# State products on 32 rows or 32 columns of the array, two tiles in turn in the first loop

### What is the reference?

```python
# 32 groups x 16 channels, each group one 64-dim complex state; L = 16 meta + 512 positions
bu_r = jnp.einsum('blgc,gpc->blgp', uf, bbar_r)
bu_i = jnp.einsum('blgc,gpc->blgp', uf, bbar_i)
...
_, _, xs_r, xs_i = lax.associative_scan(combine, (a_r, a_i, bu_r, bu_i), axis=1)
y = (jnp.einsum('blgp,gcp->blgc', xs_r, c_re.astype(jnp.float32))
     - jnp.einsum('blgp,gcp->blgc', xs_i, c_im.astype(jnp.float32))
     + d_skip.astype(jnp.float32) * uf)
```

### Which lines change?

The input product now takes only the tile's 32 rows of B and u (32 rows of the array), so the zero-padded block and ScalarE's copies into it are gone. The output product takes only the tile's 32 columns of C, and writes 32 rows of PSUM. In the first loop both are issued for two tiles in turn, on odd or even steps: the two inputs go to different PSUM pairs, the two outputs to different rows of one bank, and one ScalarE instruction reads both outputs. The state tile in SBUF is doubled. As the first loop's odd inputs take PSUM pair 1, attention's logits, transposes and products alternate between the two banks of pair 0 rather than between pairs 0 and 1. In the second half tiles are issued one at a time.

```diff
+        inputs_of_two = lambda i: [((kind, 0, i + k), (2 - k, a)) for a, kind in enumerate(("bu_re", "bu_im")) for k in range(2)]
+        turn = lambda n: (0, n % 2) if hf == 0 else "turn"
...
-        xs = [temp[:, 6 * W0 + a * HALF:6 * W0 + (a + 1) * HALF] for a in range(2)]
+        xs = [[temp[:, at + a * HALF:at + (a + 1) * HALF] for a in range(2)] for at in (6 * W0, T_LOOP + SLOT)]
...
-            def b_times_u(hf, i):
-                drained(pe, ("u", hf, i // 4))
-                pe.wait_ge(b_chunk_ready, hf * NT + i + 1)
+            def b_times_u(hf, *tiles):
+                for i in tiles:
+                    drained(pe, ("u", hf, i // 4))
                 for a, kind in enumerate(("bu_re", "bu_im")):
-                    name = (kind, hf, i)
-                    vacant(pe, name)
-                    pe.matmul(pair(name)[:, 0:WIDTH[hf]], b_chunk[:, i % 4, a, :], uT[hf][:, i // 4, :],
-                              start=True, stop=True).then_inc(full_sem(name), 1)
-
-            def c_times_x(hf, i):
-                name = ("y", hf, i)
+                    for i in tiles:
+                        vacant(pe, (kind, hf, i))
+                    for i in tiles:
+                        name, q = (kind, hf, i), slice(32 * (i % 4), 32 * (i % 4) + 32)
+                        pe.matmul(pair(name)[:, 0:WIDTH[hf]], bT[q, a, i // 4, :], uT[hf][q, i // 4, :],
+                                  start=True, stop=True).then_inc(full_sem(name), 1)
+
+            def c_times_x(hf, *tiles):
+                name = ("y", hf, tiles[0])
                 vacant(pe, name)
-                y, c = pair(name)[:, 0:HALF], i - i % 4
-                pe.wait_ge(state_ready, hf * NT + i + 1)
-                four = [cd[:, a, c:c + 4, :].rearrange("p a b -> p (a b)") for a in range(2)]
-                pe.matmul(y, four[0], xs[0], start=True, stop=False)
-                pe.matmul(y, four[1], xs[1], start=False, stop=True).then_inc(full_sem(name), 1)
+                pe.wait_ge(state_ready, hf * NT + tiles[-1] + 1)
+                for a in range(2):
+                    for i in tiles:
+                        q = slice(32 * (i % 4), 32 * (i % 4) + 32)
+                        mm = pe.matmul(pair(name)[q, 0:HALF], cd[:, a, i, :], xs[i % 2][a], start=(a == 0), stop=(a == 1))
+                mm.then_inc(full_sem(name), 1)
...
-                        if hf == 0:
-                            c_times_x(0, i - 1)
+                        if hf == 0 and i % 2 == 0:
+                            c_times_x(0, i - 2, i - 1)
                         gate_part(hf, i - 1, 3)
-                    if hf == 0 and i + 1 < NT:
-                        b_times_u(0, i + 1)
+                    if hf == 0 and i % 2 and i + 1 < NT:
+                        b_times_u(0, i + 1, i + 2)
...
-            def set_b_chunk(i):
-                q = slice(32 * (i % 4), 32 * (i % 4) + 32)
-                ac.activation(b_chunk[q, i % 4], bT[q, :, i // 4, :], ACT.Copy).then_inc(b_chunk_ready, 1)
...
-                        if hf == 0:
-                            evac_y(0, i - 1)
-                        elif i < NT:
+                        if hf == 0 and i % 2 == 0:
+                            evac_y(0, i - 2, tiles=2)
+                        if hf and i < NT:
                             scale_prob(*heads[hf][i])
```

More of the change, by code:

```diff
@@ L133, in hybrid_program @@
         inputs_of = lambda h, i: [(("bu_re", h, i), (2, 0)), (("bu_im", h, i), (2, 1))]
+        inputs_of_two = lambda i: [((kind, 0, i + k), (2 - k, a)) for a, kind in enumerate(("bu_re", "bu_im")) for k in range(2)]
         output_of = lambda h, i: [(("y", h, i), (3, 1))]
+        turn = lambda n: (0, n % 2) if hf == 0 else "turn"
         if hf == 0:
-            order += inputs_of(0, 0)
+            order += inputs_of_two(0)
         for i in range(NT + 1):
             if i < NT:
-                order += [(("S",) + heads[hf][i], "turn")]
+                order += [(("S",) + heads[hf][i], turn(max(3 * i - 2, 0)))]
             if i >= 1:
-                order += [(("PT",) + heads[hf][i - 1], "turn"), (("O",) + heads[hf][i - 1], "turn")]
-                order += output_of(0, i - 1) if hf == 0 else []
+                order += [(("PT",) + heads[hf][i - 1], turn(3 * i - 1 if i < NT else 3 * i - 2)),
+                          (("O",) + heads[hf][i - 1], turn(3 * i if i < NT else 3 * i - 1))]
+                order += output_of(0, i - 2) if hf == 0 and i % 2 == 0 else []
                 order += [(("gate", hf, i - 1), (3, 0))]
-            if hf == 0 and i + 1 < NT:
-                order += inputs_of(0, i + 1)
+            if hf == 0 and i % 2 and i + 1 < NT:
+                order += inputs_of_two(i + 1)
         a, b = TILES[hf]
@@ L279, in hybrid_program @@
         y_real = [[temp[:, (2 + 2 * b + a) * W0:(3 + 2 * b + a) * W0] for a in range(2)] for b in range(2)]
-        xs = [temp[:, 6 * W0 + a * HALF:6 * W0 + (a + 1) * HALF] for a in range(2)]
+        xs = [[temp[:, at + a * HALF:at + (a + 1) * HALF] for a in range(2)] for at in (6 * W0, T_LOOP + SLOT)]
         h_tile = [temp[:, k * D:(k + 1) * D] for k in range(2)]
         hn_tile = [temp[:, (2 + k) * D:(3 + k) * D] for k in range(2)]
-        b_chunk = temp[:, T_LOOP + SLOT:T_LOOP + 2 * SLOT].rearrange("p (q a s) -> p q a s", q=4, a=2)
         query_out = [temp[:, k * HALF:(k + 1) * HALF] for k in range(2)]
@@ L329, in hybrid_program @@
         ring2_landed = [sem(f"ring2_landed{i}") for i in range(3)]
-        q_head_ready, b_zeroed, b_chunk_ready = sem("q_head_ready"), sem("b_zeroed"), sem("b_chunk_ready")
+        q_head_ready = sem("q_head_ready")
         ring3_landed = [sem(f"ring3_landed{i}") for i in range(4)]
@@ L631, in state @@
                 chain(pool.tensor_tensor(pb, yi, sx, ALU.mult))
-                if n >= 1:
-                    filled(pool, ("y", (n - 1) // NT, (n - 1) % NT))
-                chain(pool.tensor_tensor(xs[0], pa, pb, ALU.subtract))
+                if n >= 2:
+                    filled(pool, ("y", 0, i - 2 - i % 2) if hf == 0 else ("y", 0, NT - 2) if i < 2 else ("y", 1, i - 2))
+                chain(pool.tensor_tensor(xs[i % 2][0], pa, pb, ALU.subtract))
                 pool.tensor_tensor(pa, yr, sx, ALU.mult)
                 chain(pool.tensor_tensor(pb, yi, cx, ALU.mult))
-                pool.tensor_tensor(xs[1], pa, pb, ALU.add).then_inc(state_ready, 1)
+                pool.tensor_tensor(xs[i % 2][1], pa, pb, ALU.add).then_inc(state_ready, 1)
             def find_lists(hf):
@@ L818, in mixer @@
                 if hf == 0:
-                    b_times_u(0, 0)
+                    b_times_u(0, 0, 1)
                 for i in range(NT + 1):
@@ L1085, in first_operands, with evac_y @@
                     set_q_head(*heads[hf][i])
-                if hf == 0:
[L1087 to L1097, removed]
+            def evac_y(hf, i, tiles=1):
                 name, q, c = ("y", hf, i), 32 * (i % 4), i // 4
@@ L1102, in evac_y @@
                 dst = y_hold[c % 2] if hf else zT[:, c, :]
-                ac.activation(dst[q:q + 32, :], pair(name)[q:q + 32, 0:HALF], ACT.Copy).then_inc(free_sem(name), 1)
+                ac.activation(dst[q:q + 32 * tiles, :], pair(name)[q:q + 32 * tiles, 0:HALF], ACT.Copy).then_inc(free_sem(name), 1)
             def gelu_z(hf):
@@ L1130, in mixer @@
                             set_q_head(*heads[hf][i + 2])
-                        if hf == 0 and i + 4 < NT:
-                            next_b_chunk(i + 4)
                     if i >= 1:
@@ L1155, in mixer @@
                     evac_u(1, 0)
-                    for n in range(NT, NT + 4):
-                        next_b_chunk(n)
                     gelu_z(0)
@@ L1160, in mixer @@
                     evac_u(1, 2)
-                    next_b_chunk(NT + 4)
                     evac_u(1, 3)
-                    next_b_chunk(NT + 5)
-                    next_b_chunk(NT + 6)
                     evac_y(1, 0)
@@ L1177, in mixer @@
                         evac_y(1, c + 1)
-                        next_b_chunk(NT + c + 7)
                 if hf == 0:
@@ L1181, in mixer @@
                         evac_y(1, c)
-                        if c == 9:
-                            next_b_chunk(2 * NT - 1)
                 for i in TILES[hf]:
@@ L1417, in _ @@
             first_features(4)
-            dve.memset(temp[:, T_LOOP + SLOT:T_LOOP + 2 * SLOT], 0.0).then_inc(b_zeroed, 1)
             dve.wait_ge(consts_ready, 1)
@@ L1502, in add_skip @@
             def add_skip(hf, c):
-                for i in range(4 * c, 4 * c + 4):
+                for i in range(4 * c, 4 * c + 4, 1 if hf else 2):
                     drained(dve, ("y", hf, i))
```

### Where does the old version spend its time?

One profiled execution on the slowest core, in us unless ns is written; L12 is line 12 of the kernel. 1 busy time (PEld: TensorE's weight loads), 2 busy tenths in 40 slices (PEclk: granted clock), 3 DMA queues, 4 the chain that ended last, 5 costly groups with the idle time before them and its releaser, 6 DMA issues.

```text
span 1732.1 us, 20488 instructions
## 1 busy us (share of the span) xinstructions
PE 1623.2 (94%) x6590; PEld 1159.6 (67%) x6590; DVE 1187.1 (69%) x2625; ACT 343.7 (20%) x783; POOL 879.3 (51%) x1117
## 2 busy tenths in 40 slices
PE   7989999899599989988799999999999999999998
PEld 5668886687477748877356666666666666666664
DVE  5656499478664467889766667667566666767666
ACT  3244431221244101278100000001000000000001
POOL 5856467358654155800564445455455445544442
PEclk9999999999799989999899999999999999999999
DMA  6422244344898974300799999999999999999997
GB/s 210 122 73 73 69 126 146 110 147 136 306 341 290 338 264 134 122 0 0 282 394 406 409 409 408 409 409 399 408 409 409 409 409 409 409 409 407 409 406 276
DMA packets 139099, 489.47 MB, mean 283 GB/s; under 512 B 16496, under 2 KB 17008, under 8 KB 138880
## 3 DMA queue, kind: packets, MB, share of 16 engines
q0 software_dynamic: 73728, 268.47, 39.8%
q1 hardware_dynamic: 65280, 219.85, 34.8%
HBM read 483.53 MB, written 4.72 MB: 282 GB/s over the span
## 4 chain that ended last, share of the span: by engine, by line
DMA 39%; PE 35%; DVE 12%; POOL 6%; issue 5%; ACT 2%; DVEq 0%; SPq 0%; POOLq 0%; ACTq 0%
DMA ring<-in_expert_v,chosen 24%; PE pair L717 14%; DMA ring<-in_expert_rows,chosen 13%; PE pair L729 5%; PE pair L1005 3%; DVE ring L1464 3%; POOL ring L686 3%; DVE ring L1461 2%; PE pair L1021 2%; DVE temp L1701 2%; PE pair L764 1%; PE pair L996 1%; DMA temp<-in_expert_v 1%; PE pair L750 1%; PE pair L810 1%
## 5 line engine op out<-in xcount | busy, mean ns | idle before, releaser
L686 POOL DMA_INDIRECT ring<-in_expert_rows,chosen x256 | 287.9, 1125 | 359.1 <-DVE ring L1461 315.4
L1005 PE MATMUL pair<-temp,hnT 128*128 128x512 f32 x984 | 448.6, 599 | 13.3 <-DVE hnT L1340 9.2
L1464 DVE SCALAR_TENSOR_TENSOR ring<-ring,chosen 128x1024 f32<-128x1024 f32 x256 | 328.9, 1285 | 161.5 <-DMA ring<-in_expert_v,chosen 157.0
L996 PE MATMUL pair<-hnT,temp 128*128 128x256 f32 x1904 | 430.4, 379 | 0.0
L996 PEld LDWEIGHTS pair<-hnT,temp 128*128 128x128 f32 x1904 | 361.8, 190 | 100.0 <-issue 56.9
L686 POOL DMA_INDIRECT ring<-in_expert_v,chosen x256 | 258.5, 1010 | 267.2 <-DVE ring L1464 245.3
L1461 DVE SCALAR_TENSOR_TENSOR ring<-ring 128x1024 f32<-128x1024 f32 x256 | 309.5, 1223 | 112.7 <-DMA ring<-in_expert_rows,chosen 109.6
L1005 PEld LDWEIGHTS pair<-temp,hnT 128*128 128x128 f32 x984 | 186.1, 192 | 208.8 <-issue 199.2
L1314 ACT ACTIVATE hnT<-pair 128x256 f32<-128x256 f32 x119 | 45.6, 384 | 805.3 <-PE pair L996 692.1
L717 PE MATMUL pair<-hnT,gate_all 128*128 128x256 f32 x624 | 142.2, 385 | 1.4 <-issue 1.4
L717 PEld LDWEIGHTS pair<-hnT,gate_all 128*128 128x128 f32 x624 | 118.6, 193 | 17.3 <-issue 1.7
(11 more groups left out here) (291 smaller groups left out, 1938.5 us busy)
## 6 DMA issues: line engine op xcount, KB each, us to landing
temp<-in_expert_v SPq DMA_DIRECT2D x128, 512.0 KB
temp<-in_expert_u SPq DMA_DIRECT2D x119, 512.0 KB
gate_all<-in_w_query SPq DMA_DIRECT2D x27, 512.0 KB
ring<-in_w_g SPq DMA_DIRECT2D x16, 512.0 KB, 3.5
gate_all<-in_w_g SPq DMA_DIRECT2D x11, 512.0 KB
gate_all<-in_expert_u SPq DMA_DIRECT2D x9, 512.0 KB
ring<-in_w_u SPq DMA_DIRECT2D x8, 512.0 KB, 4.1
ring<-in_w_k SPq DMA_DIRECT2D x8, 512.0 KB, 3.5
```

The costliest lines, as they stand in the source:

```text
L686: pool.indirect_dma_start(out=gathered[:, g % SLOTS, :], out_offset=None, in_=(expert_rows, expert_v_rows)[part], in_offset=bass.IndirectO ...
L996: mm = pe.matmul(u_out[n % 2], u_in[:, n % 2, c * P:(c + 1) * P], hnT[:, c, FIRST[1]:L], start=(c == 0), stop=(c == DC - 1))
L1005: mm = pe.matmul(pairs[i][:, b * 512:(b + 1) * 512], weighed[n][:, i * P:(i + 1) * P], v_in[:, n % 2, b * 512:(b + 1) * 512], start=False, ...
L1464: dve.scalar_tensor_tensor(out=fin, in0=slot, scalar=wsel[:, at:at + 1], in1=fin, op0=ALU.mult, op1=ALU.add).then_inc(row_done, 1)
```

### What were the times without the change?

| what | us |
|---|---|
| median of three runs (1730.13 to 1734.9) | 1733.33 |
| the profiled execution's own time | 1734.27 |
| its span in the profile | 1732.1 |
| TensorE busy, matmuls / weight loads | 1623.2 / 1159.6 |
| DVE busy | 1187.1 |
| GpSimd (POOL) busy | 879.3 |
| ScalarE (ACT) busy | 343.7 |

### Did it help?

The kernel needs nearly the same time, 0.2% less.

The kernel after took 1728.95 us (median of 20 runs, 1724.22 to 1733.31), the kernel before 1732.72 us in the runs beside it. The ratio is 0.998, 95% interval 0.9972 to 0.9988: faster, but by only some 3.8 us.

What follows compares the result with a forecast made beforehand. TensorE was taken to set the pace in the first loop. Overlap -10.7, missing copies -4.9 and changes of shape +5 gave about -10.6 us: 1723 us, 8 times in 10 within 1712 to 1736; faster by over 0.3% 0.65.

Steps and rivals of the forecast that it cites:

- TensorE sets the pace, and a saving there is passed on: First loop: TensorE is busy 113.7 of 120 us at full clock; time saved passes on, as TensorE leads into later stages.
- Overlap of neighbours: First loop's state products: two tiles on different rows or columns overlap, three of eight passes vanish per block, saving 10.7 us.
- the fourth pass: In a block of eight passes, full overlap removes four (14.2 us in all); the prediction counted three, 10.7 us.
- ScalarE's missing copies: Before the attention product at L808: twelve copies of B's 32-row block (0.41 us) less give back about 4.9 us.
- Changes of shape: 32 in the first loop, 48 behind it: a third of 15.2 us of uncovered weight loads, 5 us lost.
- The paired output adds no wait: First loop: the paired output waits for the later tile's state only where it did before, so no wait is added.
- The way to slower: Tiles don't overlap and every change exposes its weight load: 15.2 us come on, 4.9 go, 1743.6 us; slower by over 0.3%: 0.13.

### Why was the prediction right or wrong?

The prediction was 1723 us, 10 us less than before; measured were 1728.95 us, 3.8 us less (ratio 0.998). The direction held, and the time lay within 1712 to 1736 us, but the gain was little more than a third of the forecast one, and it was no gain of over 0.3%. In what follows, the first loop is the one with 16 attention heads, the branch stage the projections behind it, and "the stretch" the loop from its second input block on, where every trace has a granted clock of 1.00.

The main cause of the outcome: the change wins in the first loop and gives about half of it back in the stage behind, because every change between the whole array, 32 rows and 32 columns costs TensorE about 0.17 us, and the stage behind has three such changes per tile and no pair that could overlap. The first loop went from 115.98 to 107.32 us, the branch projections behind it from 73.50 to 77.82 us. With the second half's products put back on the whole array, and the loop left as changed, the loop stayed at 107.3 us, the branch stage was 73.3 us and the kernel took 1722.5 us. In that run the second half's input product summed four tiles.

- **TensorE sets the pace, and a saving there is passed on.** Right. The kernel was 3.2 us ahead after the W_o stage and its span ended 3.4 us earlier. With the value projection moved between the two small products, so that the branch stage has one more change per tile, that stage took 4.2 us longer and the kernel 4.1 us.
- **Overlap of neighbours: 10.7 us, as a product's own two passes would hold up its neighbour, so that three of eight passes vanish and not four.** The overlap came, but the reason for taking less did not hold: the passes of two tiles start in pairs, mostly 6 to 7 ns apart, so half of all passes vanish. With both tiles put on the same rows or columns, so that nothing overlaps, the stretch took 106.95 us, against 95.54 us with overlap: 11.4 us. It holds seven input and eight output blocks, which at 0.92 and 0.86 us would give 13.3 us; about 1.8 us went into new waits for the state. That 10.7 lies so near 11.4 us is in part luck, as those waits, forecast at nothing, made up for about half of the fourth pass. The Trainium skill (TensorE: Matmul & The Clock Gate, Part 3, The mechanism) says that matmuls on different row groups start some 4 ns apart; this trace has 6 to 7 ns in seven of the loop's eight input blocks.
- **ScalarE's missing copies: 4.9 us.** Mis-sized, and the first reason lies in a reading: the 6.7 + 1.9 us taken as the attention product's idle time add the weight loader's idle time to that of the matmuls. From start to start, its first pass came late by 3.7 us in the whole loop, so that, and not 8.6 us, was what it lost by waiting. After the change it came late by 0.5 us. With all products on the whole array and the copies still gone, the loop took 113.91 us, 2.1 us less than before. The order in pairs took part of the rest: three times in the stretch the gate projection came so soon behind the logits that it waited for its bank to be read, and started late by 0.8 us in all. The copies and the order were not separated by a run.
- **Changes of shape: a third of an uncovered weight load of 0.19 us each, 5 us for 80 of them.** This is the step that failed: the size of one was nearly three times too small. Measured by one more change per tile in the branch stage, a step went from 7.41 to 7.61 us; from three changes, 6.91 to 7.41 us; over the stretch with its 30 changes, 101.88 to 106.95 us. That is 0.17 to 0.20 us each, nearly the whole weight load that the forecast took as its upper bound. Together they cost 5.1 us in the stretch and 4.3 us in the branch stage. In the W_o stage only 0.34 us was left of 19 changes, as TensorE's own waits there covered them (its idle time fell from 5.07 to 3.48 us). So it was nearly 10 us in all, twice the forecast. The trace shows the loader idle at both edges of an input block, and the first load beginning with the first pass of the new shape. The Trainium skill (TensorEngine Tiling (Array Packing), Key Properties) says that changing the tiling mode drains TensorE; the first pass of a new shape does start later here, 0.309 instead of 0.216 us behind the one before it, but no run here shows whether TensorE has drained by then.
- **The paired output adds no wait.** Missed, by a little: with the loop shorter, GpSimd's state came late for four of the eight pairs, by 0.07 to 0.93 us, 1.8 us in all. Before, only the loop's first output product waited for its state.
- **The way to slower: no overlap, and every change exposing its weight load, 1743.6 us.** It didn't come, as the tiles overlap. The price of a change did come near that of a whole weight load, and when the overlap was taken away the kernel took 1739.8 us: without overlap, the small shapes are a loss.

By the traces, counting the same passes on both sides of the stretch (before, one output product of 0.86 us ran ahead of it): in the loop -2.2 us for order and copies, +5.1 for the changes and -11.4 for the overlap, -8.5 of the 8.66 us; then +4.3 us and +0.3 us behind it; about -4.0 us, against 3.8 us measured. Against the forecast sum, the changes of shape miss by nearly 5 us and the copies by 2.7 us, and the overlap gave 0.7 us more.

That a change costs time in two places was read from the trace's edges; what TensorE does in the first of them was not tested.

### What carries over to other kernels?

Small products on parts of the array paid here by overlap alone: single passes on 32 rows followed each other at 0.216 us, as those on 128 do. So count two things before the change, the passes that will really find a neighbour on other rows or columns, and the changes of shape, at about 0.17 us each here where TensorE sets the pace; a single small product between large ones only pays the second. Where both kinds of place exist, as in the two halves here, give each its own form. The 1722.5 us with the second half on the whole array are a hint of what that is worth and no more, as the second half's zero-padded block and ScalarE's copies into it, which the result needs there, were left out. And read a wait from start to start of the matmuls: the idle time of the weight loader is not theirs.

### What did the runs show of the hardware?

- Two float32 products on different rows overlap pass for pass, with starts 6 to 7 ns apart in seven of the loop's eight blocks (up to 36 ns in the first), though each product is two passes; on different columns the starts are 6 to 34 ns apart. Eight passes took 1.11 and 1.05 us.
- A change of shape cost time in two places: 0.09 us ahead of the first pass of the new shape (0.309 instead of 0.216 us), and about 0.10 us ahead of the second, when the new shape has 128 columns to load; going to 32 columns, whose load takes 0.109 us instead of 0.19, the second cost only 0.02 us. So a change to 32 columns took about 0.12 us and every other 0.20 us.
- A weight load of 32 rows took 184 ns, nearly as long as one of 128 rows (190); one of 32 columns took 109 ns.
- At the beginning of the loop of the kernel after, TensorE stood idle for 3.65 us, and from 99.74 to 102.50 us, right behind that, the granted clock was 0.50, the lower of its two levels (1.2 GHz). The timeline shows four gate passes in 1.91 us that take 1.03 us elsewhere:

```profile
99.74 0.45 PE L802 MATMUL pair<-ident,gate_all 128*128 128x128 f32 x1 [3.65 <-ACT gate_all L1105]
...
100.20 1.91 PE L731 MATMUL pair<-hnT,ring 128*128 128x256 f32 x4
```

The order in pairs puts the first two heads' logits next to each other there and leaves TensorE nothing until ScalarE has scaled the first head's probabilities. The 19 passes from 99.74 to 104.78 us took 5.04 us; at the lengths that the same passes have at full clock elsewhere in this trace (0.11 + 0.11 + 0.87 + 0.22 + 0.22 + 1.73 us) it would be 3.26 us, so by this estimate the lower clock cost some 1.8 us. The loop's beginning was 0.9 us shorter than before all the same (12.72 to 11.78 us), but only as the first output product, 0.86 us, had moved out of it; before, the beginning ran at a granted clock of 1.00.
